# Linear attention's norms on eight rows, two outer-product buffers, and picked rows of h stored repeated

**Profiler page.** One profiled execution on the slowest core, in us unless ns is written; L12 is line 12 of the kernel. 1 busy time (PEld: TensorE's weight loads), 2 busy tenths in 40 slices (PEclk: granted clock), 3 DMA queues, 4 the chain that ended last, 5 costly groups with the idle time before them and its releaser, 6 DMA issues.

```text
span 2970.1 us, 40709 instructions
## 1 busy us (share of the span) xinstructions
PE 2708.3 (91%) x16800; PEld 2286.6 (77%) x16800; DVE 1738.4 (59%) x2712; ACT 915.2 (31%) x1253; POOL 255.9 (9%) x155
## 2 busy tenths in 40 slices
PE   6899898887788599899899999999997999999999
PEld 3687686766677299699799998899986876667777
DVE  1255574523623533464526887888665777778666
ACT  1001012412111133333321004555433444444443
POOL 0000000000000000000000113435211111111000
PEclk8999998999797699899899999999998999999999
DMA  9877655456020467754356888999997999999985
GB/s 401 337 269 252 223 221 186 150 198 236 4 92 33 170 250 308 293 199 175 123 196 206 314 325 311 382 387 363 380 392 266 382 396 422 421 403 395 370 333 239
DMA packets 178143, 816.91 MB, mean 275 GB/s; under 512 B 24874, under 2 KB 107370, under 8 KB 126442
## 3 DMA queue, kind: packets, MB, share of 16 engines
q1 hardware_dynamic: 146486, 646.97, 57.1%
q0 software_dynamic: 20928, 151.08, 12.8%
q10 hardware_dynamic: 10556, 16.40, 1.7%
HBM read 777.30 MB, written 45.46 MB: 277 GB/s over the span
## 4 chain that ended last, share of the span: by engine, by line
PE 58%; DVE 18%; DMA 13%; SPq 4%; ACT 3%; issue 3%; ACTq 0%; POOL 0%; DVEq 0%
PE psum L1191 6%; PE psum L601 5%; PE psum L991 5%; PE psum L992 5%; PE psum L993 5%; DVE w_lo L2335 4%; PE psum L1142 4%; DMA ring<-in_w_peer_v 3%; PE psum L1192 3%; DMA gelu_scratch<-CK 3%; DMA ring<-in_w_ada 2%; DVE xT L1800 2%; PE psum L1232 2%; PE psum L1233 2%; PE psum L1217 2%
## 5 line engine op out<-in xcount | busy, mean ns | idle before, releaser
L2335 DVE TENSOR_TENSOR w_lo<-ring,w_hi 128x1024 fp32r<-128x1024 f32 x424 | 498.1, 1219 | 216.7 <-ACT w_hi L1641 216.6
L1191 PE MATMUL psum<-h_both,w_hi 128*128 128x384 f32 x1344 | 402.4, 368 | 28.7 <-DVE w_lo L2335 27.9
L1641 ACT ACTIVATE w_hi<-ring 128x1024 fp32r<-128x1024 f32 x424 | 412.8, 1045 | 29.4 <-ACT CK L1628 18.6
L601 PE MATMUL psum<-hT,ring 128*128 128x264 f32 x1600 | 372.2, 394 | 5.5 <-DVE xT L2065 5.5
L601 PEld LDWEIGHTS psum<-hT,ring 128*128 128x128 f32 x1600 | 308.1, 194 | 65.3 <-issue 6.5
L1192 PE MATMUL psum<-h_both,w_lo 128*128 128x192 f32 x1344 | 338.4, 252 | 0.0
L1191 PEld LDWEIGHTS psum<-h_both,w_hi 128*128 128x128 f32 x1344 | 255.3, 190 | 59.7 <-issue 59.7
L1192 PEld LDWEIGHTS psum<-h_both,w_lo 128*128 128x128 f32 x1344 | 259.5, 193 | 0.0
L1142 PE MATMUL psum<-hT,ring 128*128 128x192 f32 x1408 | 231.4, 328 | 3.4 <-ACT CK L1621 2.7
L1142 PEld LDWEIGHTS psum<-hT,ring 128*128 128x128 f32 x1408 | 230.4, 191 | 4.0 <-issue 3.0
L1217 PE MATMUL psum<-w_hi,acts 128*128 128x512 f32 x512 | 204.6, 400 | 5.1 <-DVE arena L2410 3.9
(11 more groups left out here) (449 smaller groups left out, 4660.3 us busy)
## 6 DMA issues: line engine op xcount, KB each, us to landing
ring<-in_w_peer_u SPq DMA_DIRECT2D x64, 2048.0 KB, 11.6
ring<-in_w_peer_v SPq DMA_DIRECT2D x64, 2048.0 KB, 12.8
ring<-in_w_ada SPq DMA_DIRECT2D x48, 2048.0 KB, 12.6
ring<-in_w_in SPq DMA_DIRECT2D x42, 2048.0 KB, 8.3
arena<-gelu_scratch SPq DMA_DIRECT2D x64, 384.0 KB, 5.2
arena<-route_w SPq DMA_DIRECT2D x64, 384.0 KB, 7.4
ring<-in_cache_cmp SPq DMA_DIRECT2D x64, 256.0 KB, 3.5
ring<-in_cache_slc SPq DMA_DIRECT2D x128, 128.0 KB, 2.2
```

Source lines behind the costliest of these rows:

```text
L601: mm = pe.matmul(bank[b + j][:, 0:NT], w[:, k, j * P:(j + 1) * P], hT[:, k, :], start=(k == 0), stop=(k == KT - 1))
L1191: pe.matmul(out[:, 0:2 * ND], top[:, k, c], h2_both[:, :, k, 0:ND], start=k == 0, stop=False)
L1641: act.activation(w_hi[:, s % 2, cols], ring[:, s, cols], ACT.Copy).then_inc(S["expert_hi"], 1)
L2335: dve.tensor_tensor(w_lo[:, s, cols], ring[:, s, cols], w_hi[:, s % 2, cols], ALU.subtract).then_inc(S["expert_lo"], 1)
```

**Old kernel.**

- time, median of 3 runs: 2973.59 us (2973.09 to 2981.83)
- the profiled execution's time: 2971.96 us
- its span: 2970.1 us
- TensorE matmuls busy: 2708.3 us (91%)
- VectorE busy: 1738.4 us (59%)
- ScalarE busy: 915.2 us (31%)
- DMA, mean over the span: 275 GB/s
- chain that ended last: TensorE 58%, VectorE 18%, DMA 13%

**Computes.**

```python
def _l2norm(x):
    return x * lax.rsqrt(jnp.sum(x * x, axis=-1, keepdims=True) + EPS)
def _rmsnorm(x, w):
    return x * lax.rsqrt(jnp.mean(x * x, axis=-1, keepdims=True) + EPS) * w

# linear attention
q = _l2norm(q.reshape(B, T, DN_HEADS, DN_DK)); k = _l2norm(k.reshape(B, T, DN_HEADS, DN_DK))
S = S * exp(G_last) + einsum('bhck,bhcv->bhkv', k * exp(G_last - G), v_new)
o = _rmsnorm(o, dn_norm_w) * silu(z)

# expert layer, for the chosen experts eidx of a token
act = gelu(einsum('thkd,td->thk', w_peer_u[eidx], x))
out = einsum('thk,thkd->td', wts * act, w_peer_v[eidx])
```

**Patch.** Three edits. The norms keep one sum per head: a matmul against a column selector puts the sums of eight heads on eight partitions (`norm_sums`), root and reciprocal work on 8x264 elements, and a matmul with one row of the identity spreads each head's factor over 128 partitions in PSUM (`norm_scales`), from where VectorE multiplies. TensorE no longer waits for the roots before the transposes of g; the scales are placed before, inside and behind the next projection. `vdiag` gets a second buffer. `h_rows` becomes three blocks of 128 rows: the store repeats each row, the read back is plain.

```diff
-            def head_sum(n, count):
-                pe.wait_ge(S["hn_sq"], n - 4)
-                if n >= 7:
-                    pe.wait_ge(S["hn_std"], n - 6)
-                for t in range(count):
-                    mm = pe.matmul(bank[n % 2 * 4 + t][:, 0:NT], ones[:], sq[n % 2][:, t, :], start=True, stop=True)
+            def norm_sums(i, b):
+                pe.wait_ge(S["hn_sq"], 2 * i + 2)
+                for m in range(8):
+                    mm = pe.matmul(bank[b][0:8, 0:NT], cst("onecol")[:, 13 - m:21 - m], sq[(m // 4 + 1) % 2][:, m % 4, :],
+                                   start=(m == 0), stop=(m == 7))
+                mm.then_inc(S["hn_sum"], 1)
+            def norm_scales(i, part, b):
+                for t in range(4):
+                    m = 4 * part + t
+                    mm = pe.matmul(bank[b + t][:, 0:NT], ident[0:8, m:m + 1].broadcast_to((8, P)), norm_rows[i % 2], start=True, stop=True)
                 mm.then_inc(S["hn_sum"], 1)
...
-            pe.wait_ge(S["hn_std"], 4)
+            pe.wait_ge(S["r_out"], 4)
+            norm_sums(0, 2)
+            norm_sums(1, 3)
...
-            project(0, 19, T_END, 2, PAGED[0])
+            pe.wait_ge(S["hn_done"], 1)
+            norm_scales(0, 0, 4)
+            def norm_beside(j):
+                if j:
+                    pe.wait_ge(S["hn_done"], 3)
+                    norm_scales(0, 1, 4)
+            pe.wait_ge(S["hn_std"], 2)
+            project(0, 19, T_END, 2, PAGED[0], norm_beside)
+            for part in range(2):
+                pe.wait_ge(S["hn_done"], 4 + part)
+                norm_scales(1, part, 4)
...
-            for n in (9, 10):
-                if n == 9:
-                    pe.wait_ge(S["smp_new"], 2)
-                head_sum(n, 4)
-            pe.wait_ge(S["hn_std"], 6)
+            pe.wait_ge(S["smp_new"], 2)
+            norm_sums(2, 0)
+            pe.wait_ge(S["hn_done"], 7)
+            norm_scales(2, 0, 4)
+            norm_scales(2, 1, 0)
+            pe.wait_ge(S["hn_done"], 9)
...
-                act.activation(rs[n % 2][:, 0:count, :], psum[:, n % 2 * 4:n % 2 * 4 + count, 0:NT], ACT.Sqrt,
-                               bias=epst[:], scale=scale).then_inc(S["hn_std"], 1)
+                act.activation(norm_rows[i % 2], bank[b][0:8, 0:NT], ACT.Sqrt, bias=epst[0:8, :], scale=scale).then_inc(S["hn_std"], 1)
...
+            def norm_root(i):
+                dve.wait_ge(S["hn_std"], i + 1)
+                dve.reciprocal(norm_rows[i % 2], norm_rows[i % 2]).then_inc(S["hn_done"], 1)
...
-                    if n:
-                        dve.wait_ge(S["smp_outer"], n)
-                    dve.tensor_tensor(vdiag, vtok.unsqueeze(1).broadcast_to((64, 8, P)),
+                    if n >= 2:
+                        dve.wait_ge(S["smp_outer"], n - 1)
+                    dve.tensor_tensor(vdiag[n % 2], vtok.unsqueeze(1).broadcast_to((64, 8, P)),
...
-        h_rows = nc.dram_tensor("h_rows", (N_PICK, D), F32, kind="Internal").ap()
+        h_rows = nc.dram_tensor("h_rows", (3, P, D), F32, kind="Internal").ap()
...
-                act.dma_start(h_rows, hpick[0:N_PICK, :]).then_inc(S["staged_out"], 16)
+                for g, (_, _, row, count) in enumerate(GROUPS):
+                    act.dma_start(h_rows[g].rearrange("(s t) d -> t s d", t=count),
+                                  hpick[row:row + count, :].unsqueeze(1).broadcast_to((count, P // count, D))).then_inc(S["staged_out"], 16)
...
-                act.dma_start(hpick[:], bass.AP(src.tensor, src.offset, [[0, P // count], [D, count], [1, D]])).then_inc(S["staged_out"], 16)
+                act.dma_start(hpick[:], h_rows[g]).then_inc(S["staged_out"], 16)
```

More of the change, by code:

```diff
@@ L97 @@
 CHOSEN_IN = (16 * 4, 16 * 6, 16 * 4)
-PICKED = (16 * 7, 16 * 10, 16 * 11)
+PICKED = (16 * 9, 16 * 12, 16 * 13)
 def spread(count, lo, hi):
@@ L199, in build_program @@
         rs = [work[:, 2112 + 1056 * i:2112 + 1056 * (i + 1)].rearrange("p (t n) -> p t n", t=4) for i in range(2)]
+        norm_rows = [work[0:8, 2112 + 264 * i:2376 + 264 * i] for i in range(2)]
         rtmp = work[:, 4224:5280].rearrange("p (t n) -> p t n", t=4)
@@ L244, in build_program @@
         ktok, vtok = work[0:64, 4736:4864], work[0:64, 4864:4992]
-        vdiag = work[0:64, 5120:6144].rearrange("p (m n) -> p m n", m=8)
+        vdiag = [work[0:64, a:a + 1024].rearrange("p (m n) -> p m n", m=8) for a in (5120, 0)]
         keys = arena[:, 4224:6272].rearrange("p (t n) -> p t n", t=16)
@@ L549, in gather @@
                                         ).then_inc(done, 16)
-            pool.wait_ge(S["staged_out"], 16 * 7)
+            pool.wait_ge(S["staged_out"], 16 * 9)
             take_choice(0, 32)
@@ L559, in _ @@
                     if c == N_EARLY_DOT + 4:
-                        pool.wait_ge(S["staged_out"], 16 * 9)
+                        pool.wait_ge(S["staged_out"], 16 * 11)
                         take_choice(32, 40)
@@ L833, in _ @@
                 pe.transpose(bank[1][:, 0:P], osb[:], ident).then_inc(S["r_oturned"], 1)
-            for n in range(5, 9):
-                if n == 5:
-                    pe.wait_ge(S["r_out"], 4)
-                head_sum(n, 4)
-            pe.wait_ge(S["hn_std"], 4)
+            pe.wait_ge(S["r_out"], 4)
+            norm_sums(0, 2)
+            norm_sums(1, 3)
             pe.wait_ge(S["g_rows"], 2)
@@ L849, in _ @@
             mm.then_inc(S["g_cols"], 1)
-            project(0, 19, T_END, 2, PAGED[0])
+            pe.wait_ge(S["hn_done"], 1)
[9 more added lines that the diff above has]
+                norm_scales(1, part, 4)
             pe.wait_ge(S["g_scaled"], 3)
             pe.wait_ge(S["proj_evac"], T_END + 6)
-            pe.wait_ge(S["hn_done"], 4)
+            pe.wait_ge(S["hn_done"], 6)
             for hb in range(2):
@@ L979, in _ @@
                 for m in range(2):
-                    mm = pe.matmul(bank[b + m], ktok, vdiag[:, 4 * m:4 * m + 4, :].rearrange("p m n -> p (m n)"), start=True, stop=True)
+                    mm = pe.matmul(bank[b + m], ktok, vdiag[n % 2][:, 4 * m:4 * m + 4, :].rearrange("p m n -> p (m n)"), start=True, stop=True)
                 mm.then_inc(S["smp_outer"], 1)
-            for n in (9, 10):
-                if n == 9:
-                    pe.wait_ge(S["smp_new"], 2)
-                head_sum(n, 4)
-            pe.wait_ge(S["hn_std"], 6)
+            pe.wait_ge(S["smp_new"], 2)
[4 more added lines that the diff above has]
+            pe.wait_ge(S["hn_done"], 9)
             def three_pass(out, w, w_top, x, x_top, start, stop):
@@ L1354, in head_square, with norm_std @@
                 if n >= 7:
-                    act.wait_ge(S["hn_sum"], n - 6)
+                    act.wait_ge(S["hn_sum"], (n - 5) // 2)
                 act.activation(sq[n % 2][:, 0:count, :], PR[:, t0:t0 + count, :], ACT.Square).then_inc(S["hn_sq"], 1)
[L1358 to L1361, removed]
-                act.activation(rs[n % 2][:, 0:count, :], psum[:, n % 2 * 4:n % 2 * 4 + count, 0:NT], ACT.Sqrt,
-                               bias=epst[:], scale=scale).then_inc(S["hn_std"], 1)
+            def norm_std(i, b, done, scale):
+                act.wait_ge(S["hn_sum"], done)
+                act.activation(norm_rows[i % 2], bank[b][0:8, 0:NT], ACT.Sqrt, bias=epst[0:8, :], scale=scale).then_inc(S["hn_std"], 1)
             convolved(5)
@@ L1436, in _ @@
             act.activation(rows2[:, 1, :], rows2[:, 1, :], ACT.Ln, bias=ones[0:H, 0:1]).then_inc(S["g_scaled"], 1)
[L1437 to L1441, removed]
+            for i in range(2):
+                for n in (5 + 2 * i, 6 + 2 * i):
+                    head_square(n, T_DNQ + 4 * (n - 5), 4)
+                norm_std(i, 2 + i, i + 1, 1.0)
             act.activation(PR[:, T_Z:T_END, :], PR[:, T_Z:T_END, :], ACT.Silu).then_inc(S["z_silu"], 1)
@@ L1499, in _ @@
                 head_square(n, T_DNV + 4 * (n - 9), 4)
-            for n in (9, 10):
-                head_std(n, 4, 1.0 / P)
+            act.wait_ge(S["hn_done"], 6)
+            norm_std(2, 0, 7, 1.0 / P)
             act.wait_ge(S["dn_out"], 1)
@@ L1583, in take_rows @@
                 act.wait_ge(S["scores_in"], 4)
-                act.dma_start(h_rows, hpick[0:N_PICK, :]).then_inc(S["staged_out"], 16)
+                for g, (_, _, row, count) in enumerate(GROUPS):
+                    act.dma_start(h_rows[g].rearrange("(s t) d -> t s d", t=count),
+                                  hpick[row:row + count, :].unsqueeze(1).broadcast_to((count, P // count, D))).then_inc(S["staged_out"], 16)
             def pick_rows(g):
-                _, _, row, count = GROUPS[g]
-                src = h_rows[row:row + count, :]
-                act.dma_start(hpick[:], bass.AP(src.tensor, src.offset, [[0, P // count], [D, count], [1, D]])).then_inc(S["staged_out"], 16)
+                act.dma_start(hpick[:], h_rows[g]).then_inc(S["staged_out"], 16)
             def softmax_exp(m):
@@ L1651, in gathered_work @@
```

(23 more changed lines are left out.)

**Outcome.** Faster: a run takes 1.1% less time than it did.

The kernel after takes 2942.52 us (median of 4 runs, 2917.21 to 2943.72). The kernel before, run beside it, takes 2973.34 us (4 runs, 2965.51 to 2981.83). The ratio is 0.9887, with a 95% interval from 0.9859 to 0.9915: faster by 1.13%, or 30.8 us by the medians. So the spans of two single traces can differ by over 20 us with no change at all, and what a trace shows of one stretch counts for more than its span.

What follows compares the result with a forecast made beforehand. TensorE was taken as the limit over most of the span, but in the linear attention a chain of waits through VectorE's reciprocals. Gains of 4, 8, 9 to 10 and 1 us summed to 22 us: 2951 us, between 2942 and 2965.

Steps and rivals of the forecast that it cites:

- the read back of the picked rows: Stored rows: write grows from 576 KB to 3 MB, the read becomes plain; 1 us gained.
- the linear attention: Stretch where engines take turns, the chain of waits running through VectorE's reciprocals; 21 us of gain forecast.
- The norms of q and k: Two reciprocals of 6.76 and 6.67 us become 1.7 us each and transposes start earlier; 4 us gained after costs.
- the sixteen scale matmuls: New TensorE work in normalising q and k, 0.36 us each, 5.7 us given back.
- The outer products: With two buffers TensorE no longer idles 1.31 us per step; seven or eight waits go, 8 us or more gained.
- The output norms: Two reciprocals of 6.7 us become one of 1.7, scales add 1.5 us, one root goes; 9 to 10 us gained.
- The assumption that the refilled slots keep up: Slots refilled after the states' store were assumed to land in order of issue; no size given.
- The rival on the slow side: Larger write ahead of gelu stores makes TensorE wait some 30 us for their buffers, 2983 us; slower given 0.04.

**Why the prediction was off.**

**The main cause of the outcome is the read back of the picked rows, which the prediction put at 1 us.** With the picked rows alone changed the kernel gains 18.5 us (0.62%, with an interval from 0.37 to 0.88%); with the linear attention alone changed it gains nothing that can be measured (0.09%, at most 0.29%). In the traces of before and after, 28.5 of the 29.7 us lie in the expert tiles between 1797 and 2317 us of the kernel before. The two parts leave 0.42 of the 1.13% to the noise or to an effect of one on the other; which of the two was not settled. The step that failed was this: "A gelu store that landed after 32.63 us cost TensorE under 3 us, so I count 1 us gained." That was the first of three read backs, where the gelu results had slack. At the third, the gelu store behind the read back took 42.12 us, VectorE waited 27.91 us for it, and TensorE stood idle for 22.71 us, because the split of the next weights stands behind that wait in VectorE's program. The page of the profile before said so in another row; its end gives the idle time of TensorE just before these matmuls, and what ended most of it, VectorE's split of the weights (`w_lo`):

```profile
L1191 PE MATMUL psum<-h_both,w_hi 128*128 128x384 f32 x1344 | 402.4, 368 | 28.7 <-DVE w_lo L2335 27.9
```

I looked at one of the three places and took it for all.

**What made the read back slow was its shape more than the repeated rows.** The transfer's outermost dimension had 4 entries for the two groups of 32 tokens and 16 for the samples. The trace of before tells the two apart. Here is the gelu store issued right behind the read back with 16 (at 2089.2 us), then the one right behind the third read back, with 4 (at 2202.1 us); the time to landing, in us, stands last:

```profile
gelu_scratch<-CK ACTq DMA_DIRECT2D x1, 192.0 KB, 21.2
...
gelu_scratch<-CK ACTq DMA_DIRECT2D x1, 192.0 KB, 42.1
```

With an outermost dimension of 4 over rows that are each read once, the gelu store still took 42.09 us, and the kernel, which had the enlarged store too, was slower than before (ratio 1.0065). With the same rows read four times by four plain copies it took 23.09 us and the kernel gained 0.39%. With 128 rows in one plain copy, as in the change, it took 17.97 us. The DMA packets in the traces show the same. The third read back of the kernel before moved its 128 packets of 8 KB in 37.8 us, with never more than 4 of them under way at once; with an outermost dimension of 4 over rows read once it was 37.1 us and 4 again (in the first read back of the kernel before, a fifth overlaps for 0.5 us). In the kernel after it was 8.5 us with up to 14 under way, with the four plain copies 15.3 us and up to 13, and for the samples of the kernel before 15.9 us and up to 10. The Trainium skill, page "DMA: Bandwidth & Descriptors", section "Why a DMA increments its semaphore by 16 and not by 1", says that a DMA is split over the largest number of engines, up to 16, that divides the slowest dimension of both its sides. The section "Rules for kernel authors" of that page of the Trainium skill names a leading zero-stride broadcast of c copies as confined to at most c engines. By that rule the slow read backs ran on 4 engines and the others on 16, and the packets under way agree; the traces do not name the engine of a packet. Reading each row four times was not the main cost; whether it is a part of the 5 us between 23.09 and 17.97 us stays open.

**The norms of q and k were forecast to gain 4 us, and no run shows a gain.** Two things were right: both reciprocals left the chain, and the transposes of g started early (735.6 us; 733 was estimated, and 744.55 us was the start before). The failed term is the sixteen scale matmuls, put at 5.7 us from "2.86 for eight". Those eight records were four matmuls, since each f32 matmul leaves two. The scales measured 11.8 us (3.86, 2.04, 2.04 and 3.88 us in TensorE's timeline), and the sixteen sums cost no less than before (9.6 against 9.3 us). The broadcast of g started 3.2 us later instead of 4 us earlier. A further 6.6 us went by the outer products: the stretch between, with the same work, took 207.2 instead of 200.6 us at a granted clock of 0.77 instead of 0.81, and TensorE was busy for 168.2 instead of 159.6 us. With the old norms of q and k put back into the kernel after, this stretch took 200.7 us at 0.82; over all traces it took 202.4 to 207.2 us behind the new norms (three traces) and 200.6 to 202.1 us behind the old ones (five). Whether the norms lower the clock further on, and how, wasn't settled, and by the times the kernel with the old norms can't be told from the kernel after (2927.31 and 2931.67 us).

**The outer products were right in mechanism and undersized: 8 us forecast, 11.9 us measured** (37.7 to 25.8 us). The waits of 1.31 us, seven of them and 9.2 us in all, shrank to one of 0.72 us, and besides the granted clock was 0.60 instead of 0.56 over the stretch. In the run with the old norms of q and k, where it was 0.77, the stretch took 20.7 us.

**The output norms were oversized: 9 to 10 us forecast, 4.3 us measured** (31.9 to 27.6 us). The forecast is also not what its own terms make: two reciprocals (13.4 us) less one of 1.7 us and less scales of 1.5 us are 10.2 us, and the root that goes took 1.1 us, so some 11 us. The failed term is again TensorE's: the scales took 5.96 us where 1.5 were counted, and all eight sums (5.84 us) now stand ahead of the root, where the first four (3.49 us) did before. The table load for the root (1.28 us), which ran beside the sums before, follows them now. The reciprocal, estimated at 1.7 us, took 1.80 us. The assumption that the refilled slots keep up held: the first merge waited for VectorE's split, not for a load.

**The sum was 22 us, and the measured gain 30.8 us by the medians.** Near as that looks, it rests on luck, as errors cancel: 21 us were forecast for the linear attention and 1 us for the picked rows. The linear attention was worth 6 us in the traces of before and after. Over more traces the work from the softplus of the decay to the first late merge took 318.9 to 322.9 us in four with the old linear attention and 306.7 to 313.2 us in three with the new, so 6 to 16 us, and by the times of the run with it alone at most some 9 us. The picked rows alone were worth 18.5 us. The rival on the slow side, that the enlarged store holds up the gelu stores behind it, exists: such a store took 34.89 us. But TensorE waited 4.97 us for it, 2.3 us more than at that place before, not 30.

**What to carry to other kernels.**

Look at every place where a pattern occurs, not at the first: the same transfer cost 3 us of TensorE where its follower had slack and 23 us where it had none. Ask of a DMA what stands behind it in its queue and what stands behind the wait in the engine's program, and give a transfer an outermost dimension of many entries (behind a read back with 16 and more the next store landed in 18 to 23 us, behind one with 4 in 42 us), with a repeat inside or as separate plain copies. When work moves from VectorE to TensorE, count matmuls, not records, and price them at the clock that the stretch is granted.

**What the runs showed of the hardware that was not expected.**

- One transfer of 1 MB with an outermost dimension of 4 held up more than its own queue: from 2200 to 2245 us of the kernel before the DMA engines were 94% busy at 285 GB/s, and a 2 MB weight tile took 25.3 us to land (median, 2195 to 2250 us); in the kernel after, from 2192 to 2213 us, they moved 419 GB/s, and a weight tile took 13.6 us (2185 to 2215 us). With the picked rows alone changed it was 14.5 us, with an outermost dimension of 4 over rows read once 29.0 us.
- The store with every row repeated holds up what follows as well, though its outermost dimension is 32 for two of its three groups: a gelu store behind it took 33.6 to 35.2 us in five traces. It moves 3 MB, three times what a read back moves; how much of the delay is due to that was not tried.
- A stretch can look full and yet be granted the low clock: in the kernel after, from 932.6 to 962.3 us, TensorE is busy for 28.6 of 29.7 us, most of it with 128 records of matmuls of two columns, and the granted clock is 0.50, the level of 1.2 GHz.
